# The weight sums of the seven-product FFN slots on GpSimd instead of VectorE

**Profiler page.** The page is one execution under the profiler, slowest core; times in us unless marked ns, Lnnn a source line. Parts: engine busy times, 40 slices in busy tenths (PEclk is TensorE's granted clock), DMA queues, the critical chain, the costliest instruction groups (busy, mean ns, idle before and its releaser), DMA issues.

```text
span 2401.7 us, 45889 instructions
## 1 busy us (share of the span) xinstructions
PE 2289.9 (95%) x18823; PEld 2193.8 (91%) x18823; DVE 1606.8 (67%) x1925; ACT 850.3 (35%) x1043; POOL 406.0 (17%) x314
## 2 busy tenths in 40 slices
PE   7999999998999999999999999999999988999998
PEld 7999999985689999999999999979897878999998
DVE  6566575678957575667666576777767768666563
ACT  6232233224535232234333233443343334333233
POOL 0000003580021000002000004165242434000002
PEclk9999999997999999999999999989999999999999
DMA  4242425574622242324242324334242322242422
GB/s 126 66 122 77 119 67 166 167 235 125 192 55 73 79 115 71 106 79 114 64 116 84 111 74 120 106 106 137 80 133 83 110 62 73 59 117 79 114 79 80
DMA packets 412888, 248.56 MB, mean 103 GB/s; under 512 B 12659, under 2 KB 387803, under 8 KB 412689
## 3 DMA queue, kind: packets, MB, share of 16 engines
q1 hardware_dynamic: 412279, 246.28, 36.0%
q10 hardware_dynamic: 460, 0.20, 0.0%
HBM read 232.48 MB, written 14.61 MB: 103 GB/s over the span
## 4 chain that ended last, share of the span: by engine, by line
PE 69%; DVE 15%; POOL 6%; ACT 4%; issue 2%; DMA 2%; SPq 1%; ACTq 0%; POOLq 0%; DVEq 0%
PE PS L243 44%; PE PS L827 16%; DVE wl L220 2%; POOL prod L1229 2%; DVE cbuf L1596 2%; PE PS L1439 1%; ACT wh L216 1%; PE PS L2266 1%; POOL ms_b L2036 1%; POOL ms_t L2038 1%; POOL ms_b L2034 1%; DVE rstd L310 1%; POOL ms_t L2032 1%; DVE tcl L908 1%; PE PS L2269 1%
## 5 line engine op out<-in xcount | busy, mean ns | idle before, releaser
L243 PE MATMUL PS<-hh,wh 128*128 128x260 f32 (+1 forms) x2512 | 516.8, 287 | 20.1 <-DVE hl L292 4.6
L243 PE MATMUL PS<-hh,wl 128*128 128x260 f32 (+1 forms) x2512 | 510.0, 285 | 0.0
L243 PE MATMUL PS<-hl,wh 128*128 128x260 f32 (+1 forms) x2512 | 509.9, 285 | 0.0
L220 DVE TENSOR_TENSOR wl<-raw,wh 128x2048 fp32r<-128x2048 f32 (+2 forms) x187 | 339.3, 1815 | 138.1 <-ACT wh L216 136.7
L243 PEld LDWEIGHTS PS<-hh,wh 128*128 128x128 f32 (+1 forms) x2512 | 390.6, 190 | 33.0 <-issue 23.0
L243 PEld LDWEIGHTS PS<-hh,wl 128*128 128x128 f32 (+1 forms) x2512 | 390.3, 190 | 0.2
L243 PEld LDWEIGHTS PS<-hl,wh 128*128 128x128 f32 (+1 forms) x2512 | 390.0, 190 | 0.2
L216 ACT ACTIVATE wh<-raw 128x2048 fp32r<-128x2048 f32 (+2 forms) x187 | 266.6, 1425 | 281.3 <-PE PS L243 225.2
L283 POOL TENSOR_TENSOR sqr<-xT 128x520 f32 (+1 forms) x47 | 53.4, 1136 | 1594.2 <-DVE xT L1000 1397.4
L243 PE MATMUL PS<-hid_h,wh 128*128 128x260 f32 x1408 | 285.7, 284 | 2.1 <-DVE hid_l L994 2.1
L243 PE MATMUL PS<-hid_h,wl 128*128 128x260 f32 x1408 | 283.9, 283 | 0.0
(11 more groups left out here) (389 smaller groups left out, 4427.4 us busy)
## 6 DMA issues: line engine op xcount, KB each, us to landing
raw<-in_ffn_gate_dram SPq DMA_DIRECT2D x88, 512.0 KB, 4.0
raw<-in_ffn_up_dram SPq DMA_DIRECT2D x88, 512.0 KB, 5.2
raw<-in_ffn_down_dram SPq DMA_DIRECT2D x128, 256.0 KB, 3.0
raw<-in_m_in_proj_dram SPq DMA_DIRECT2D x40, 512.0 KB, 5.3
raw<-in_ffn_down_dram SPq DMA_DIRECT2D x64, 192.0 KB, 2.6
raw<-in_ab_in_proj_dram SPq DMA_DIRECT2D x20, 512.0 KB, 5.5
page<-in_cache_sb_v_dram SPq DMA_DIRECT2D x34, 256.0 KB, 3.0
ms_b<-in_state_ssm_dram SPq DMA_DIRECT2D x32, 256.0 KB, 3.6
```

The lines of the kernel that those rows point to most:

```text
L220: dve.tensor_tensor(wl[:, p, 0:cols], raw[:, p, 0:cols], wh[:, p, 0:cols].bitcast(F32), ALU.subtract).then_inc(w_ready, 1)
L243: ins = pe.matmul(out, x[:, k0, c:c + m], y[:, k, half * H2:(half + 1) * H2], start=k == 0 and a == 0, stop=k == nk - 1 and a == 2)
```

**Timings so far.**

| what | before |
|---|---|
| median of 3 runs | 2405.8 us (2400.58 to 2406.0) |
| the profiled execution's own time | 2403.55 us |
| its span | 2401.7 us |
| mean granted TensorE clock | 0.978 of full speed |
| TensorE matmul busy | 2289.9 us (95%) |
| VectorE busy | 1606.8 us (67%) |
| ScalarE busy | 850.3 us (35%) |
| GpSimd busy | 406.0 us (17%) |
| four weight-sum operations, 40 each, on VectorE | 27.5, 27.7, 27.4 and 27.7 us |

**Task.**

```python
def swiglu_ffn(x, norm_w, w_gate, w_up, w_down):
    h = rmsnorm(x, norm_w)
    return (jax.nn.silu(h @ w_gate) * (h @ w_up)) @ w_down
...
        xp = xp + 0.5 * swiglu_ffn(xp, *f1)
        xs = xs + 0.5 * swiglu_ffn(xs, *f1)
```

**Change tried.** The function that forms the four sums of a seven-product slot moves from VectorE's program to GpSimd's, which gets its own loop over the gate-and-up slots. The semaphore t_dve is renamed t_sum and is now counted up by both engines: by VectorE for the token sums, by GpSimd for the weight sums. GpSimd also waits on w_ready, so that wsum is not overwritten before the low part of the previous seven-product slot has been formed. GpSimd's own norm sums at the end of each FFN follow after the new loop. ScalarE, TensorE and the DMA queue keep their order and their wait counts.

```diff
                 @block.gpsimd
                 def _(pool):
 
+                    def weight_sums(p, half, z, ready):
+
+                        pool.wait_ge(landed[p], 32 * half + 32)
+                        pool.wait_ge(t_sum, TW + 4 * z)
+                        pool.wait_ge(w_ready, ready)
+                        pool.tensor_tensor(wsum[:, S1], raw[:, p, A21], raw[:, p, A22], ALU.add).then_inc(t_sum, 1)
+                        pool.wait_ge(t_sum, TW + 4 * z + 1)
+                        pool.tensor_tensor(raw[:, p, A21], raw[:, p, A21], raw[:, p, A11], ALU.add)\
+                            .then_inc(t_sum, 1)
+                        pool.tensor_tensor(wsum[:, S2], wsum[:, S1], raw[:, p, A11], ALU.add).then_inc(t_sum, 1)
+                        pool.wait_ge(t_sum, TW + 4 * z + 3)
+                        pool.tensor_tensor(wsum[:, S4], wsum[:, S2], raw[:, p, A12], ALU.add).then_inc(t_sum, 1)
+
+                    for phase in phases:
+                        kind, part, s0, iters = phase
+
+                        def slot(t, u):
+                            n = N0 + s0 + u
+                            if u == 1 and not (isinstance(t, int) and t == iters - 1):
+                                weight_sums(n % 2, (n + 2) // 2 + t, zn(part, t) + 1, n + 3 + 2 * t)
+                            if begins7(kind, part, t, u):
+                                weight_sums((n + 1) % 2, (n + 1) // 2, zn(part, t), n + 3)
+
+                        if kind == "f":
+                            run(pool, phase, slot, peel=True)
+
                     s0 = NS_FFN - KB
                     norm_zero(pool, ni + 1)
...
-                        def weight_sums(p, half, z):
-
-                            dve.wait_ge(landed[p], 32 * half + 32)
-                            dve.wait_ge(t_dve, TW + 4 * z)
-                            dve.tensor_tensor(wsum[:, S1], raw[:, p, A21], raw[:, p, A22], ALU.add).then_inc(t_dve, 1)
...
-                            if more and is7:
-                                weight_sums(n % 2, (n + 2) // 2 + t, z + 1)
                             if is7:
                                 seven_first(4 - b, z)
...
-                            if more and not is7:
-                                weight_sums(n % 2, (n + 2) // 2 + t, z + 1)
                             if begins7(kind, part, t, u):
-                                weight_sums((n + 1) % 2, (n + 1) // 2, z)
                                 seven_lo(0, n + 1, (n + 1) % 2, z)
                                 seven_lo(1, n + 1, (n + 1) % 2, z)
```

More of the change, by code:

```diff
@@ L485, in bass_trunk @@
         t_act = sem("t_act")
-        t_dve = sem("t_dve")
+        t_sum = sem("t_sum")
         NZ = [n // 2 - int(i == 0) for i, (_, n) in enumerate(FPARTS)]
@@ L662, in slot @@
                                     act.wait_ge(w_used, n + 3 + 2 * t)
-                                    act.wait_ge(t_dve, TW + 4 * (zn(part, t) + 1) + 2)
+                                    act.wait_ge(t_sum, TW + 4 * (zn(part, t) + 1) + 2)
                                     act.activation(wh[:, n % 2, :], raw[:, n % 2, :], ACT.Copy).then_inc(t_act, 1)
@@ L667, in slot @@
                                     act.wait_ge(w_used, n + 2)
-                                    act.wait_ge(t_dve, TW + 4 * zn(part, 0) + 2)
+                                    act.wait_ge(t_sum, TW + 4 * zn(part, 0) + 2)
                                     act.activation(wh[:, (n + 1) % 2, :], raw[:, (n + 1) % 2, :], ACT.Copy)\
                                         .then_inc(t_act, 1)
-                                    act.wait_ge(t_dve, TW + 4 * zn(part, 0) + 4)
+                                    act.wait_ge(t_sum, TW + 4 * zn(part, 0) + 4)
                                     act.activation(wsh[:, :], wsum[:, :], ACT.Copy).then_inc(w_hi, 1)
@@ L675, in slot @@
                                 if more:
-                                    act.wait_ge(t_dve, TW + 4 * (zn(part, t) + 1) + 4)
+                                    act.wait_ge(t_sum, TW + 4 * (zn(part, t) + 1) + 4)
                                     act.activation(wsh[:, :], wsum[:, :], ACT.Copy).then_inc(w_hi, 1)
@@ L719, in token_split @@
                             for k in ks:
-                                act.wait_ge(t_dve, TD + tcount(k, 3))
+                                act.wait_ge(t_sum, TD + tcount(k, 3))
                                 act.activation(tch[:, :, k, :], tf[k % 2], ACT.Copy).then_inc(t_act, 1)
@@ L813, in seven_products @@
                             tc = lambda i: (tch[:, i, :, :], tcl[:, i, :, :])
-                            pe.wait_ge(t_dve, TD + 4 * KH)
+                            pe.wait_ge(t_sum, TD + 4 * KH)
                             for name, bank, (ah, al), (bh, bl) in (
@@ L894, in token_mix @@
                                 dve.tensor_tensor(t4[:, T1:T3 + 1, :], x4[:, 0:4:3, :],
-                                                  x4[:, 1:2, :].to_broadcast([P, 2, H2]), ALU.subtract).then_inc(t_dve, 1)
-                                dve.wait_ge(t_dve, TD + tcount(k, 1))
+                                                  x4[:, 1:2, :].to_broadcast([P, 2, H2]), ALU.subtract).then_inc(t_sum, 1)
+                                dve.wait_ge(t_sum, TD + tcount(k, 1))
                                 dve.scalar_tensor_tensor(out=t4[:, T2, :], in0=t4[:, T3, :], scalar=-1.0, in1=x4[:, 0, :],
-                                                         op0=ALU.mult, op1=ALU.subtract).then_inc(t_dve, 1)
-                                dve.wait_ge(t_dve, TD + tcount(k, 2))
+                                                         op0=ALU.mult, op1=ALU.subtract).then_inc(t_sum, 1)
+                                dve.wait_ge(t_sum, TD + tcount(k, 2))
                                 dve.scalar_tensor_tensor(out=t4[:, T4, :], in0=t4[:, T2, :], scalar=-1.0, in1=x4[:, 2, :],
-                                                         op0=ALU.mult, op1=ALU.subtract).then_inc(t_dve, 1)
+                                                         op0=ALU.mult, op1=ALU.subtract).then_inc(t_sum, 1)
                         def token_split(u):
@@ L908, in token_split @@
                                 dve.tensor_tensor(tcl[:, :, k, :], tf[k % 2], tch[:, :, k, :].bitcast(F32),
-                                                  ALU.subtract).then_inc(t_dve, 1)
-                        def weight_sums(p, half, z):
-                            dve.wait_ge(landed[p], 32 * half + 32)
-                            dve.wait_ge(t_dve, TW + 4 * z)
-                            dve.tensor_tensor(wsum[:, S1], raw[:, p, A21], raw[:, p, A22], ALU.add).then_inc(t_dve, 1)
[L916 to L921, removed]
+                                                  ALU.subtract).then_inc(t_sum, 1)
                         def seven_first(x, z):
```

**Estimate beforehand.** TensorE was taken to bound the FFN stages. Plus 5 us for wsl and minus 3.5 us for wl summed to plus 1.5 us, with 2407 us expected and a range of 2400 to 2414 us.

**Effect.** Run time stayed within half a per cent, up by 0.23%.

The changed kernel takes 2408.49 us (median of 20 runs, 2405.64 to 2411.72) against 2402.55 us for the kernel before in the same comparison (2399.64 to 2406.53). The ratio is 1.0023 with a 95% interval of 1.0017 to 1.003: slower by 0.23%, some 4 to 7 us. The profiled execution spans 2404.8 us, 3.1 us more than that of before.

A forecast was written before the change was run, and what follows sets the result against it.

The forecast's parts named there:

- no change that counts: Whole kernel: the net plus 1.5 us leaves the time within 0.3% of the kernel before, chance 0.75.
- The first sums cannot begin early: At the four FFN starts: wsum also holds the token sums, which VectorE finishes just before; no size of its own.
- wsl moves by about 1.3 us in each FFN: At each FFN start: GpSimd's second sum comes 0.9 to 1.4 us later, delaying the chain to wsl; plus 5 us.
- The four waits for wl: Two slots on, VectorE's split has no 2.75 us of sums ahead; four TensorE waits of 0.9 us vanish, minus 3.5 us.
- In the later slots TensorE hides GpSimd's sums: In later slots: GpSimd's sums, 5 to 6 us, begin when the weights land, and TensorE's current slot hides them.
- plus 1.5 us: Whole kernel: plus 5 us for later wsl and minus 3.5 us for vanished wl waits.
- The named danger: At FFN starts: additions take 1.7 us or more, 2 us or more lost per FFN, wl waits kept; about 2414 us.

**Why the prediction was right, and what it left out.**

The prediction was 2407 us and "no change that counts" (75%); the time was 2408.49 us, with a loss of 0.23%. The main cause of the loss is the first seven-product slot of each FFN, four of the forty: with these four alone on GpSimd the kernel took 2409.69 us against 2403.87 us before, and with these four alone put back on VectorE 2398.8 us. There TensorE waits until VectorE has formed wsl, the low parts of the weight sums, and the chain of work to wsl now begins with GpSimd's slower additions: the four waits grew by 5.0 us together, and behind two of them TensorE's clock fell where it had not before.

That the time itself came so close is in part luck. The prediction added 1.5 us to 2405.8 us, the median of three executions; over twenty executions the kernel before took 2402.55 us. So the change cost 5.9 us by the medians, about four times what was added up, and the high starting figure made up for most of the missing part.

- **The first sums cannot begin early, since their buffer also holds the token sums.** Right. GpSimd's wait there is ended by VectorE's last token sum, and with a scratch of their own for the token sums the kernel took 2398.92 us (ratio 0.9981 to the kernel before) instead of 2408.49 us (1.0023).
- **wsl moves by about 1.3 us in each FFN, plus 5 us.** Right. TensorE's waits for it went from 8.2 to 13.2 us, 1.2 to 1.3 us at each of the four. GpSimd's additions took 1.29 us there, as against 0.69 us on VectorE. The Trainium skill (GPSIMD Engine Reference, 3.1 Elementwise) gives 1.96 times for an fp32 addition of 2048 columns; these traces, with 512 columns, show 1.29 over 0.69, 1.9 times.
- **The four waits for wl, an ordinary slot's low part, two slots on, vanish, minus 3.5 us.** Right for three of the four, which were 2.9 us and are gone. The fourth was misread: it stood at the start of the first FFN, before any sum, and went from 0.55 to 0.36 us. So the total fell from 3.5 to 0.4 us.
- **In the later slots TensorE hides GpSimd's sums.** Right: with only the 36 later slots on GpSimd the kernel took 0.9978 (0.9968 to 0.9989) of the time before, a gain somewhat above the 3.5 us. A slot's sums took 6.7 us in the mean of all forty and not 5 to 6, since the two engines slow each other away from the starts, and that stayed hidden.
- **The sum, "plus 1.5 us", was too small,** because it counted a wait of TensorE at its own length. It left out a term: the granted clock behind the wait. In the profiled executions the clock fell to 1.2 GHz after waits of 2.73 and 4.19 us in the third and fourth FFN, where it had stayed at 2.4 GHz before; the products then started 0.22 us apart instead of 0.12 us, and TensorE did 72 and 70 products in the next 10 us instead of 82, which at 0.12 us each is 1.2 and 1.4 us. With extra products that fill the waits, the chain to wsl unchanged and the start of the useful products nearly so, the clock stayed full in all four FFNs and the kernel took 2401.34 us, against 2403.87 us for the kernel before in the same comparison. About 2.4 us of what that gave back lie in the first FFN, where the clock had been low before the change too.
- **The named danger, that the two engines slow each other at the starts, did not come.** All four additions there took 1.29 us, and VectorE was waiting for ScalarE.

Against the profiles: plus 5.0 us of waits for wsl, minus 3.1 us of waits for wl, and about 2.6 us for the clock make 4.5 us; the FFNs of the two profiled executions differ by 3.7 us, and the timed runs by some 4 to 7 us. The split between wait and clock in the timed runs stays open: the loss with the four first slots alone moved (0.23%) and the gain with the other 36 alone moved (0.22%) add up to nothing, while the whole change loses 0.23%.

**What to carry to other kernels.**

Before moving work to an idle but slower engine, ask for each instance what releases it and what waits for its result: an average instance may be hidden while the first of each stage, released late because its buffer is still scratch for something else, stands on the path. Count a lengthened wait of TensorE not only by its own length but also by what the clock costs behind it, and look for that in the product counts and the granted clock, since busy time hides it. Where only a few instances are hurt, leave those where they were: here, with four of forty left on VectorE, that turned a loss of 0.23% into a gain of 0.22%.

**What the hardware showed that was not expected.**

- The length of a wait alone does not tell whether TensorE's clock falls behind it. In these runs it stayed full after 2.99 us (kernel before, fourth FFN) and after 2.74 us (only the first slots on GpSimd, third FFN), and fell after 2.73 us (changed kernel, third FFN).
- GpSimd and VectorE stretch each other when VectorE reads two operands from SBUF. In the changed kernel the split of 128x2048 at the fourth FFN took 3.40 us instead of 2.29, a product of 128x520 at the third 1.31 us instead of 0.70, and GpSimd's fourth addition of a slot 2.50 us in the mean of 40 instead of the 1.29 us it takes at the FFN starts. VectorE's operations that read one of the two from PSUM stayed at 0.70 us. The Trainium skill (GPSIMD Engine Reference, 1. Specifications) names contention with VectorE instructions that have two SBUF inputs; these rows agree.
